# Two heads per doubling step, earlier home-row splits, and fixed matmuls between the sums of each border's norm

### What does this kernel compute?

```python
# layer 2, gated DeltaNet (8 heads, head width 128, chunked); the triangular solve is the doubling stage
A = jnp.where(strict, kk * dec * bc[..., :, None], 0.0)
sol = lax.linalg.triangular_solve(A + I, rhs, left_side=True, lower=True, unit_diagonal=True)
...
O = rmsnorm(O, o_gain) * jax.nn.silu(og)
m = O.reshape(B, Lp, DN_HD) @ w_out
# the border between a mixer and the FFN, and between the FFN and the next mixer
h = h + rmsnorm(m, norm_mix_post[i])
f = conv_ffn(rmsnorm(h, norm_ffn_pre[i]), ...)
h = h + rmsnorm(f, norm_ffn_post[i])
# second block: MLA, its layer norm, then the shared keys and values of the last mixer
x = layer_norm(ALPHA * x + mla_mixer(x, ...), ln_g[0], ln_b[0])
kv = x @ w_kv
```

### What does the change do?

The doubling loop takes two heads per step on TensorE and VectorE: both `x_of`, then both `update`, then both `turn`, then the values and the gate tiles of both; a turn now comes four heads behind instead of three. Of the fixed matmuls at its end 6 stand where twice 4 stood. The splits of the three home rows go ahead of the last pair's maxima (on VectorE two of them behind its probabilities). Three fixed matmuls follow each sum of the norms pre1, pre2 and pre3; the block before each post spread grows from 8 to 14; the one before the DeltaNet output's spread from 8 to 16, and 6 more follow it. In the layer norm after MLA, `centre(0, 1)` moves behind `normed(0, 0)`.

```diff
@@ -549,9 +549,10 @@
             for _ in range(count):
                 nc.tensor.matmul(bank[at][:, 0:2 * P], ones_r, fixed_r[:, 0:2 * P], start=True, stop=True)
 
-        def sums_pe(pe, name, tiles, cols, where=3):
+        def sums_pe(pe, name, tiles, cols, where=3, fill=0):
             for j in range(tiles):
                 sum_tile(pe, name, j, tiles, cols, where=where)
+                keep_clock(fill)
 
         def x_split_act(act, src, cols, base, ready):
             for j in range(KT):
@@ -1087,6 +1088,10 @@
 
             def tail_split(k):
                 split_after(act, split_hi, ("w_mla_out", "w_moba_out")[f - 1], k, 0)
+            if f == 1:
+                for i in range(HOMES):
+                    act.wait_ge(value_in[i], 16)
+                    nc.scalar.activation(value_hi[:, i, :], value_raw[:, i, :], ACT.Copy).then_inc(value_hi_done, 1)
             exps(PAIRS - 1)
             scaled_probs(PAIRS - 1)
             tail_split(0)
@@ -1095,10 +1100,6 @@
             prime(act, f"ln{f}")
             tail_split(2)
             tail_split(3)
-            if f == 1:
-                for i in range(HOMES):
-                    act.wait_ge(value_in[i], 16)
-                    nc.scalar.activation(value_hi[:, i, :], value_raw[:, i, :], ACT.Copy).then_inc(value_hi_done, 1)
 
         def attention_dve(dve, st, f):
             c0, c1 = span(f)
@@ -1300,19 +1301,23 @@
 
             def tail_split(k):
                 split_after(dve, split_lo, ("w_mla_out", "w_moba_out")[f - 1], k, 0)
+            def home_lo(i):
+                dve.wait_ge(value_hi_done, i + 1)
+                nc.vector.tensor_tensor(value_lo[:, i, :], value_raw[:, i, :], value_hi[:, i, :].bitcast(F32),
+                                        ALU.subtract).then_inc(value_lo_done, 1)
+            if f == 1:
+                home_lo(0)
             maxima(PAIRS - 1)
             probs(PAIRS - 1)
+            if f == 1:
+                home_lo(1)
+                home_lo(2)
             tail_split(0)
             tail_split(1)
             outputs(PAIRS - 1)
             outputs_lo(PAIRS - 1)
             tail_split(2)
             tail_split(3)
-            if f == 1:
-                for i in range(HOMES):
-                    dve.wait_ge(value_hi_done, i + 1)
-                    nc.vector.tensor_tensor(value_lo[:, i, :], value_raw[:, i, :], value_hi[:, i, :].bitcast(F32),
-                                            ALU.subtract).then_inc(value_lo_done, 1)
 
         def late_low_pool(pool, f):
             c0, c1 = span(f)
@@ -1451,7 +1456,7 @@
         O_SPREAD = [(0, 0)] + [(4, n * width(TAIL)) for n in range(DNH - 1)]
 
         SPLIT_AT = (3, 6)
-        LOW_SPLITS = (9, 14, 17, 21, 25, 31)
+        LOW_SPLITS = (8, 12, 16, 20, 24, 30)
         ROW_PLACE = ((6, 256), (6, 128), (6, 0), (4, 0), (2, 0), (1, 0), (0, 0))
 
         def sub_row(k):
@@ -1463,7 +1468,7 @@
                 return bank[3][:, 512 - T:512]
             return bank[5 if d == 1 else 7][:, 0:T]
 
-        STEP_TILES = {n: 2 if (n - DNH) % 5 == 0 else 1 for n in range(DNH, LEVELS * DNH)}
+        STEP_TILES = dict(zip(range(DNH, LEVELS * DNH, 2), (2, 2, 2) + (3, 2, 3) * 3 + (2, 2, 2, 2)))
 
         def dn_bank(d, which):
             return bank[which + 4 * (d % 2)]
@@ -1668,20 +1673,26 @@
                 turn(n)
                 if n in (0, TURN_FIRST - 1):
                     gate_tiles(2)
-            for n in range(DNH, LEVELS * DNH + 4):
-                if n < LEVELS * DNH:
-                    x_of(n)
-                if n >= LEVELS * DNH and n - 2 < LEVELS * DNH:
+            for n in range(DNH, LEVELS * DNH + 4, 2):
+                two = (n, n + 1)
+                for i in two:
+                    if i < LEVELS * DNH:
+                        x_of(i)
+                if n == LEVELS * DNH:
                     pe.wait_ge(dn["d_in"], (LEVELS - 1) * DNH)
-                    keep_clock(4, 4)
-                if DNH <= n - 2 < LEVELS * DNH:
-                    update(n - 2)
-                if TURN_FIRST + n - DNH < DNH:
-                    turn(TURN_FIRST + n - DNH)
-                if DNH <= n - 3 < (LEVELS - 1) * DNH:
-                    turn(n - 3)
-                if turn_at(n) is not None:
-                    turn_values(turn_at(n))
+                    keep_clock(6, 4)
+                for i in two:
+                    if DNH <= i - 2 < LEVELS * DNH:
+                        update(i - 2)
+                for i in two:
+                    if TURN_FIRST + i - DNH < DNH:
+                        turn(TURN_FIRST + i - DNH)
+                for i in two:
+                    if DNH <= i - 4 < (LEVELS - 1) * DNH:
+                        turn(i - 4)
+                for i in two:
+                    if turn_at(i) is not None:
+                        turn_values(turn_at(i))
                 gate_tiles(STEP_TILES.get(n, 0))
 
             keep_clock(7, 4)
@@ -1748,10 +1759,12 @@
                     mm = nc.tensor.matmul(bank[b0 + g][:, at:at + n_t], tb("row_to")[r, hd * P:(hd + 1) * P], rstd[r, 0:n_t],
                                           start=True, stop=True)
                 mm.then_inc(dn["ospread"], 1)
-            keep_clock(8)
+            keep_clock(16)
             pe.wait_ge(dn["oinv"], 1)
             for hd in range(DNH):
                 spread_o(hd)
+            pe.wait_ge(dn["onorm"], 1)
+            keep_clock(6, 1)
             for k in range(KT - 2):
                 pe.wait_ge(dn["olo"], k + 1)
                 for j in range(4):
@@ -1914,8 +1927,8 @@
             st.settle()
             gate_silu(0)
             gate_silu(1)
-            silu_of = {1: 2, 10: 3, 16: 4, 23: 5, 30: 6}
-            split_of = {4: 1, 6: 2, 11: 3, 17: 4, 24: 5, 31: 6}
+            silu_of = {1: 2, 10: 3, 16: 4, 22: 5, 28: 6}
+            split_of = {4: 1, 6: 2, 11: 3, 17: 4, 23: 5, 29: 6}
             for n in range((LEVELS - 1) * DNH):
                 if n in silu_of:
                     gate_silu(silu_of[n])
@@ -2087,7 +2100,7 @@
                 nc.vector.tensor_tensor(full, own, blocks_of, ALU.mult).then_inc(dn["d"], 1)
             for n in range(TURN_FIRST + 1):
                 expand(n)
-            for n in range(DNH, LEVELS * DNH + 2):
+            def masked(n):
                 if n < LEVELS * DNH:
                     lv = n // DNH
                     dve.wait_ge(dn["clear"], lv)
@@ -2100,9 +2113,8 @@
                     else:
                         nc.vector.tensor_tensor(lower(by_chunk(x_slot(n)), lv), lower(by_chunk(bank[n % 2][0:C, 0:TP]), lv),
                                                 lower(masks, lv), ALU.mult).then_inc(dn["x_out"], 1)
-                if TURN_FIRST + 1 + n - DNH < DNH:
-                    expand(TURN_FIRST + 1 + n - DNH)
-
+
+            def subtracted(n):
                 if n > DNH + 1:
                     k, lv = n - 2, (n - 2) // DNH
                     dve.wait_ge(dn["dd"], k - DNH + 1)
@@ -2113,6 +2125,14 @@
                     else:
                         nc.vector.tensor_tensor(upper(by_chunk(d_tr[:, k % DNH, :]), lv), upper(by_chunk(d_tr[:, k % DNH, :]), lv),
                                                 upper(by_chunk(bank[2 + k % 2][0:C, 0:TP]), lv), ALU.subtract).then_inc(dn["d"], 1)
+            for n in range(DNH, LEVELS * DNH + 2, 2):
+                masked(n)
+                masked(n + 1)
+                for i in (n, n + 1):
+                    if TURN_FIRST + 1 + i - DNH < DNH:
+                        expand(TURN_FIRST + 1 + i - DNH)
+                subtracted(n)
+                subtracted(n + 1)
                 if n in LOW_SPLITS:
                     split_after(dve, split_lo, "w_dn_gate", LOW_SPLITS.index(n), 0)
             for c in range(NC):
@@ -2661,9 +2681,9 @@
             ln_statistics(dve, st, 0, 0, 0)
             ln_statistics(dve, st, 0, 0, 1)
             centre(0, 0)
-            centre(0, 1)
             ln_inverse(dve, st, 0, 0)
             normed(0, 0)
+            centre(0, 1)
             normed(0, 1)
             next_split(4)
             low(0, 0)
@@ -2715,28 +2735,28 @@
             small_pe(pe, "w_forget", bank[3][:, 0:T], 16)
             attention_pe(pe)
             tail_pe(pe)
-            keep_clock(8)
+            keep_clock(14)
             spread_pe(pe, "post0")
             keep_clock(18)
-            sums_pe(pe, "pre1", KT, FULL)
+            sums_pe(pe, "pre1", KT, FULL, fill=3)
             keep_clock(8)
             spread_pe(pe, "pre1")
             keep_clock(8)
             ffn_pe(pe, 0)
             down_pe(pe)
-            keep_clock(8)
+            keep_clock(14)
             spread_pe(pe, "post1")
             keep_clock(18)
-            sums_pe(pe, "pre2", KT, FULL)
+            sums_pe(pe, "pre2", KT, FULL, fill=3)
             keep_clock(8)
             spread_pe(pe, "pre2")
             keep_clock(8)
             pe.wait_ge(tables_in, 16)
             dn_pe(pe)
-            keep_clock(8)
```

(3 more changed lines are left out.)

### Where does the old version spend its time?

How to read it: one execution, slowest core, us unless ns; L and a number is a source line. 1 busy time by engine, 2 the same in 40 slices (tenths; PEclk the granted TensorE clock), 3 DMA queues, 4 the chain that set the end, 5 groups by cost and what they waited for, 6 DMA issues and landing times.

```text
span 1177.2 us, 25213 instructions
## 1 busy us (share of the span) xinstructions
PE 1129.6 (96%) x9420; PEld 1033.0 (88%) x9420; DVE 808.9 (69%) x1557; ACT 710.2 (60%) x1455; POOL 70.4 (6%) x80
## 2 busy tenths in 40 slices
PE   5999999999999989999999999999999999999997
PEld 4888888899999979989888889999877998789985
DVE  4888884777774467887545467887466666757776
ACT  6777765556654447875435466666346776546663
POOL 0000000012110000002000001111000000000000
PEclk9999999899999989999999989999999999999999
DMA  7433434255556525440210426665654646354431
GB/s 249 148 107 107 131 100 139 61 170 169 175 148 185 143 84 188 147 150 19 84 56 19 133 71 205 220 184 190 212 165 132 193 137 218 104 159 131 142 126 54
DMA packets 48432, 163.59 MB, mean 139 GB/s; under 512 B 5376, under 2 KB 7808, under 8 KB 47840
## 3 DMA queue, kind: packets, MB, share of 16 engines
q1 hardware_dynamic: 48352, 162.49, 43.7%
HBM read 161.42 MB, written 1.05 MB: 138 GB/s over the span
## 4 chain that ended last, share of the span: by engine, by line
PE 82%; DVE 10%; ACT 5%; issue 2%; DMA 1%; SPq 0%; DVEq 0%; ACTq 0%
PE banks L407 19%; PE banks L408 18%; PE banks L409 17%; PE banks L2247 4%; PE banks L2248 4%; PE banks L2249 4%; DVE w_lo L390 2%; ACT w_hi L385 2%; PE banks L883 2%; PE banks L861 1%; PE banks L846 1%; PE banks L550 1%; PE banks L1665 1%; PE banks L843 1%; DVE m L583 1%
## 5 line engine op out<-in xcount | busy, mean ns | idle before, releaser
L390 DVE TENSOR_TENSOR w_lo<-raw,w_hi 128x1024 fp32r<-128x1024 f32 (+5 forms) x318 | 368.9, 1164 | 156.9 <-ACT w_hi L385 155.0
L407 PE MATMUL banks<-x_hi,w_hi 128*128 128x272 f32 (+2 forms) x1496 | 442.3, 296 | 6.0 <-DVE x_lo L563 2.1
L408 PE MATMUL banks<-x_lo,w_hi 128*128 128x272 f32 (+2 forms) x1496 | 429.2, 287 | 0.0
L409 PE MATMUL banks<-x_hi,w_lo 128*128 128x272 f32 (+2 forms) x1496 | 427.8, 286 | 0.0
L385 ACT ACTIVATE w_hi<-raw 128x1024 fp32r<-128x1024 f32 (+5 forms) x318 | 310.5, 980 | 99.1 <-PE banks L409 62.1
L407 PEld LDWEIGHTS banks<-x_hi,w_hi 128*128 128x128 f32 x1496 | 283.0, 189 | 17.3 <-issue 7.8
L408 PEld LDWEIGHTS banks<-x_lo,w_hi 128*128 128x128 f32 x1496 | 283.4, 189 | 0.3
L409 PEld LDWEIGHTS banks<-x_hi,w_lo 128*128 128x128 f32 x1496 | 283.0, 189 | 0.0
L1441 POOL TENSOR_TENSOR hid<-g_e,u_y 128x272 f32<-128x272 f32 (+1 forms) x44 | 49.4, 1124 | 534.2 <-ACT g_e L1385 534.2
L1411 DVE SCALAR_TENSOR_TENSOR g_y<-banks,par,g_y 128x271 f32<-128x271 f32 (+1 forms) x88 | 43.3, 492 | 44.6 <-ACT u_y L1378 39.0
L993 ACT ACTIVATE p_e<-s_m,mx 128x128 f32<-128x128 f32 (+3 forms) x112 | 47.7, 428 | 34.1 <-DVE mx L1136 24.6
(11 more groups left out here) (359 smaller groups left out, 1985.4 us busy)
## 6 DMA issues: line engine op xcount, KB each, us to landing
raw<-w_up SPq DMA_DIRECT2D x88, 512.0 KB, 4.7
raw<-w_attn SPq DMA_DIRECT2D x32, 512.0 KB, 4.1
raw<-w_dn SPq DMA_DIRECT2D x24, 512.0 KB, 3.6
raw<-w_moba SPq DMA_DIRECT2D x24, 512.0 KB, 3.6
raw<-w_down SPq DMA_DIRECT2D x22, 512.0 KB, 4.0
raw<-w_down SPq DMA_DIRECT2D x16, 384.0 KB, 3.2
raw<-w_mla SPq DMA_DIRECT2D x16, 384.0 KB, 3.2
raw<-w_down SPq DMA_DIRECT2D x16, 320.0 KB, 3.2
```

What stands on the lines that cost most here:

```text
L390: nc.vector.tensor_tensor(w_lo[:, at, 0:wd], raw[:, at, 0:wd], w_hi[:, at, 0:wd].bitcast(F32), ALU.subtract).then_inc(lo_done, 1)
L407: nc.tensor.matmul(dst, hi, src[0][:, k, c0:c1], start=first, stop=False)
L408: nc.tensor.matmul(dst, hi, src[1][:, k, c0:c1], start=False, stop=False)
L409: return nc.tensor.matmul(dst, lo, src[0][:, k, c0:c1], start=False, stop=last)
```

### How fast was the old version?

| what | us |
| --- | --- |
| median of 3 runs | 1175.6 |
| the profiled execution, its own time | 1179.03 |
| its span | 1177.2 |
| TensorE busy | 1129.6 (96%) |
| VectorE busy | 808.9 (69%) |
| ScalarE busy | 710.2 (60%) |
| share of TensorE in the chain that ended last | 82% |
| eight fixed matmuls, from 419.33 us, granted clock 1.00 | 1.14 |
| eight fixed matmuls, from 682.43 us, granted clock near 0.52 | 2.01 |
| one product matmul of the DeltaNet output, up to 649.59 us | 0.21 to 0.22 |
| the same after 649.74 us | 0.12 |

### What was predicted before the run?

The prediction took TensorE to bound nearly everything, with gains where it waits or its clock is lower. Four terms sum to 10.3 us, cut to 9.6 as the clock may not hold everywhere: 1166 us, range 1161.5 to 1171.5.

### Faster or slower?

New time over old: 0.9955, so close to no change.

The kernel after takes 1171.06 us (median of 22 runs, 1169.74 to 1179.43) against 1175.68 us before (22 runs, 1174.03 to 1183.37). The ratio is 0.9955, 95% interval 0.9943 to 0.9967: faster by 0.45%, 5.3 us by the ratio, 4.6 us by the medians. The time lies just inside the forecast range, 5.1 us above the forecast of 1166, and less than 0.5% faster, the case that had a chance of 0.18.

What follows compares the result with a forecast made beforehand.

Steps and rivals of the forecast that it cites:

- the case that had a chance of 0.18: Whole kernel: its time stays within 0.5% of the time before, chance 0.18.
- Doubling stage: DeltaNet's doubling loop: two heads per step make small same-shape matmuls cheaper and shrink a 0.68 us VectorE wait; 2.5 us saved.
- Layer norm after MLA: Norm after MLA: moving the home-row splits removes TensorE's 2.06 us wait and the slow matmuls after it; 3 us saved.
- DeltaNet output: Output norm of DeltaNet: added fixed matmuls hold the clock, so about 28 products take 0.121 us instead of 0.217; 2.7 us saved.
- Three borders: Sums and spreads at three borders: added fixed matmuls hold the clock but queue ahead; 0.7 us saved each, 2.1 together.
- The strongest way to slower: Borders: clock falls anyway, three fixed matmuls cost 0.75 us per sum, each border grows about 3.5 us; about 1181 us.

### Why the range held and the size did not

The main cause of the gain is the doubling loop with two heads per step: the kernel after with the old loop put back takes 1174.08 us instead of 1171.06, 3.0 us more, and the stage is 3.2 us shorter with the new loop (55.28 us, against 58.50 in that kernel). Put alone into the kernel before, the new loop made it 4.0 us faster (1171.89 against 1175.85 us, ratio 0.9966, 0.9948 to 0.9984). The move of the home-row splits adds about 2.1 us. The fixed matmuls brought no measurable time. Forecast were 9.6 us; 4.6 came. The time of 1171.06 us lies 0.4 us inside the end of the range, 1171.5, and that is luck in part: two of the four terms of the sum, 4.8 of its 10.3 us, brought nothing.

- **Doubling stage, forecast 2.5 us: right, a little low, with one wrong reason.** The forecast took 0.12 us per pair of x_of groups and for some turns, from small matmuls that follow their own shape. The profile after shows 0.12 for x_of (0.50 us for 36 instead of twice 0.31), and for two turns 0.63 us instead of twice 0.38, another 0.13. An estimate from these rows: 16 pairs of x_of give 1.9 us at most (in the later levels the pairs save less), 12 pairs of turns 1.6 us, and the fixed matmuls at the loop's end, 6 for twice 4, 0.6 us (0.71 instead of twice 0.67), which the forecast left out. Part of the stage's gain is thus fewer fixed matmuls and not the pairing. Against this stand two new waits of TensorE for VectorE at the start, 0.49 and 0.45 us, as VectorE's expansions now come behind two masks. That leaves 3.2 us, as measured. The forecast also took a gap of 0.68 us for a wait for VectorE that the pairs would shrink. The chain calls it "issue", time in which TensorE waited for nothing that the profile shows, and such gaps were 0.79 and 0.34 us in the kernel after: that reading was wrong.

- **Layer norm after MLA, forecast 3 us: the mechanism is right, the size was the mis-sized term.** The splits of 3.5 us left VectorE's chain ahead of the norm, and TensorE's wait of 2.06 us went. The stretch takes 21.04 us instead of 23.16 in unchanged kernels whose clock held, 2.1 us less. The rest of the 3 us was slow matmuls behind the wait: in the profiled execution of before the clock was 0.76 over 7 us there and the stretch took 24.73 us, and in none of the three other profiles with the old order (23.15 to 23.17 us).

- **DeltaNet output, forecast 2.7 us: this step failed.** The forecast read 28 products at the lower clock in one profile and took them for a cost of every execution. With those fixed matmuls alone the kernel took 1175.93 us against 1175.85, and the interval of the ratio leaves a gain of 1.4 us at most. Of four profiles with the old code here two lost 2.7 us, one 1.5 us and one nothing, 1.7 us in the mean. With the added matmuls the clock was 1.00 in all four profiles, and the stretch took 43.16 to 43.20 us. So they seem to hold the clock there, as forecast, and still the median did not fall; where the time went stays open. The Trainium skill says under TensorE: Matmul & The Clock Gate, Part 1: The HAM clock gate, that the chip sets the clock by how busy the array has been, and that the monitor's windows run freely and do not follow the kernel. The traces agree in this: the same instructions ran at a granted clock of 0.74 in one execution and 1.00 in another.

- **Three borders, forecast 2.1 us: this step failed, and its sign is the other one if any.** The clock rose to 1.00 in all three, as forecast. But the forecast counted only about 0.2 us a border for the new matmuls' queue ahead of the sums and the spread (0.87 us of clock, of which it took 0.7). In the second border the queue costs 2.1 us: 18.44 us, against 16.31 in an unchanged border whose clock was 1.00 as well. The 14 instead of 8 fixed matmuls hold the spread back by 0.7 us. Three behind each sum take 0.55 us, with the sum's 0.26 a period of 0.81; VectorE's last three tiles come 0.35 us apart, and so the sums end about 1.1 us later. The three behind the last sum make the next block 1.50 us instead of 1.15. Even where the lower clock had stretched it, the unchanged second border took only 17.13 to 17.52 us. The third border with its FFN takes 223.0 us changed, and 221.4 to 221.6 unchanged in four profiles; only in the profile from which the forecast was read did the block of eight there take 2.01 us instead of 1.14 or 1.15, and the stretch 222.7. The first is even (218.4 against 217.6 to 219.1). Alone these matmuls gave a ratio of 0.9998 (0.9979 to 1.0016), and without them the kernel after takes 1170.21 us instead of 1171.06, at a mean clock of 0.991 instead of 0.998. That they cost about 1 us is likely and not shown.

- **The base.** The savings were read off an execution that took 1179.03 us, and were subtracted from the median of 1175.6. Its mean clock of 0.985 was among the lowest of the kernel before, so that part of the forecast sum was spent on these 3.4 us. The profiles differ by 8.4 us, the medians by 4.6.

- **The strongest way to slower**, that the clock would fall in the borders all the same, did not come: it was 1.00 there. Its other half, fixed matmuls longer than the time between two tiles, did come even at the full clock: with the late spread they made the second border about 1 us longer than the one with the fallen clock (18.44 against 17.52), and not 3.5.

One thing stays open. Of the 52 runs of the kernel before in the two sets of experiments 17 took 1179.5 us or more, at a granted clock of 0.982 to 0.988, and the others 1172 to 1177 us. The kernels with the doubling loop or the border matmuls had none, but for one of 22 of the kernel after at 1179.43 us. This is the likely reason why the new loop alone gained 4.0 us by the medians and not 3.0: its median is 3.0 us under that of the 24 shorter runs of before (1174.9) in its set. Why it has none of the long ones was not tried. Where such a run loses time can be read in part from the profiled execution of before (1179.03 us, 0.985), which is almost as long. Against the profiled execution of the kernel with the fixed matmuls of the DeltaNet output alone (1172.55 us) it is longer by 2.6 us at the DeltaNet output, 1.6 in the layer norm, and 1.2 in the second and again in the third border, and 0.8 shorter up to the second border.

### What carries over to other kernels?

Price what a lower clock costs over several executions before a filler is added against it: one profile shows where the clock fell once, not what the median pays. A filler between dependent steps must fit its shortest slot as it runs there (three took 0.55 us, and the last tiles came 0.35 us apart), or it becomes the chain; a mean clock that rises from 0.99 to 1.00 is no gain by itself. Small matmuls of one shape that stand side by side took about 0.12 us less for each pair of groups here, and that gain shows in the time.

### What did the runs show of the hardware?

- Where the clock falls varies from execution to execution of the same instructions: the DeltaNet output of unchanged code had 0.74, 0.74, 0.87 and 1.00 over 13 us in four profiles. This was not expected.
- Eighteen matmuls of 32 x 32 take 0.31 us behind another shape and about 0.19 us behind their own; three transposes of 96 x 96 take 0.38 us, six take 0.63.
- A fixed matmul of 256 columns took 0.13 us in a row of 18 (2.34 us) and 0.18 us in threes between small sums (0.55 us), both at a granted clock of 1.00.
- Gaps of TensorE with nothing to wait for lie in the doubling stage of each kernel and differ in size: 0.68 us before, 0.96 with the home rows alone, 0.35 and 0.59 in the kernel after with the old loop, 0.79 and 0.34 in the kernel after, and 0.24, 0.77 and 1.34 with the doubling loop alone. Their sums in the last two, 1.13 and 2.35 us, differ by the same 1.2 us as the stages of these profiles (55.28 and 56.48 us). What the gaps are was not tried.
